# Triangles of an attention applied to the exponentials on VectorE, with a reworked front and contiguous weight blocks

### What does this kernel compute?

```python
# per batch element: x (2048, 1024) f32; 16 heads of 64, 4 KV groups
h = rmsnorm(x, norm_w)
proj = h @ w_in                      # 1024 x 9776
h_a, b_a, c_a, z_a, q, k_c, v_c, k_s, v_s, k_w, v_w, g_nsa, z_b, g_mix = split(proj)
y_a = (b_a * causal_conv3(c_a * h_a) * silu(z_a)) @ w_proj_a
# three branches, ALiBi slopes, each a masked softmax:
#   compressed: 127 blocks of 32 keys (stride 16), through a small MLP
#   selected:   the 8 best blocks of 64 keys by compressed importance, causal
#   window:     0 <= t - key < 512
o = sum over branches of gate * softmax(q k - slope * dist, masked) v
y_b = (o * silu(z_b)) @ w_proj_b
mixed = sigmoid(g_mix[0]) * y_a + sigmoid(g_mix[1]) * y_b
out = rmsnorm(x + mixed @ w_out, final_norm_w)
```

### What does the change do?

The triangles leave TensorE, except in the steps of head 0 of group 0: VectorE takes the minimum of the exponentials and a constant tile (3e38 where kept, 0 where masked) in place, and the values matmuls of such a step wait for that. The values run three steps behind the scores instead of two. VectorE's loop is shifted by one step, and the three taps of the convolution are spread over steps. O_st gets a third buffer. In the front, half of the transposed tiles are evicted by VectorE instead of ScalarE, six query projections move between the key/value blocks, and the first keys' and values' projections move behind it, into the compression and the first attention steps. The weights are laid out on the host so that each block is contiguous, loads are ordered anew, gates are computed before the compression, and the tail has four x buffers.

```diff
+    c["cap"] = np.stack([np.where(k <= t, 3e38, 0.0), np.where(k > t, 3e38, 0.0)], 1).astype(np.float32)
...
-    by_seg = {-1: []}
-    by_seg[-1] += [("kc", p, tg) for tg in range(4) for p in range(4)]
-    by_seg[-1] += [("Q", tg, h) for tg in range(3) for h in range(2)]
-    by_seg[-1] += [(kind, 0, tg) for tg in range(4) for kind in "KV"]
+    by_seg = {-2: [], -1: [(kind, 0, tg) for tg in range(4) for kind in "KV"]}
+    for tg in range(4):
+        by_seg[-2] += [("kc", p, tg) for p in range(4)]
+        by_seg[-2] += [("Q", tg, h) for h in range(2)] if tg < 3 else []
...
+def _masked_late(s):
+
+
+    return s.kind != "c" and not (s.g == 0 and s.hl == 0) and any(p.r >= 0 or (s.kind == "w" and p.r + 4 >= 0 and p.r + 4 <= 3) for p in s.pieces)
+
+
+LATE = [s.n for s in STEPS if _masked_late(s)]
+LATE_AT = {n: i + 1 for i, n in enumerate(LATE)}
...
+TAPS = {}
+for _j in DENSE:
+    if _j.kind == "c":
+        for _k in range(3):
+            TAPS.setdefault(min(_j.n + 1 + _k, JOB["b", _j.a, _j.b].n), []).append((_j, _k))
...
+    O_sts.append(nc.alloc_sbuf_tensor_at("s_O_st2", [128, 3, 4, 4, 65], F32, offset=base + at_F))
...
-        for _ in dense:
-            pass
+            if tg < 3:
+
+                for _ in range(16):
+                    next(dense)
...
+        if s.n >= 3:
+
+            tensor.wait_ge(s_exp, s.n - 2)
...
-                up = p.r >= 0
-                lo = s.kind == "w" and 0 <= p.r + 4 <= 3
+                up = p.r >= 0 and s.n not in LATE_AT
+                lo = s.kind == "w" and 0 <= p.r + 4 <= 3 and s.n not in LATE_AT
...
+        if s.n in LATE_AT:
+            tensor.wait_ge(s_cap, LATE_AT[s.n])
+        else:
+            tensor.wait_ge(s_exp, s.n + 1)
...
-            if s.kind == "w" and s.first and s.hl == 0 and s.tg == 0:
-                tensor.wait_ge(s_k, 8 * (s.g + 1))
-                tensor.wait_ge(s_v, 4 * (s.g + 1))
+            if s.kind == "w" and s.first and s.hl == 0:
+                tensor.wait_ge(s_k, 8 * s.g + 2 * s.tg + 2)
+                tensor.wait_ge(s_v, 4 * s.g + s.tg + 1)
             pe_scores(s)
-            for _ in range(QUOTA[s.n]):
+            for _ in range(QUOTA[s.n] - (16 if s.n == 0 else 0)):
                 next(dense)
-            if s.n >= 2:
-                pe_pv(STEPS[s.n - 2])
+            if s.n >= 3:
+                pe_pv(STEPS[s.n - 3])
+        pe_pv(STEPS[-3])
...
+        scalar.copy(hT[:, :, tt * 128:(tt + 1) * 128], psbf(0).rearrange("p (k t) -> p k t", k=8)).then_inc(s_hTe, 1)
...
+    def dve_hT(tt):
+        vector.wait_ge(s_xT, tt + 1)
+        vector.tensor_copy(hT[:, :, tt * 128:(tt + 1) * 128], psbf(1).rearrange("p (k t) -> p k t", k=8)).then_inc(s_hTo, 1)
...
+    def dve_cap(s):
+
+        P = Pbs[s.n % 4]
+        vector.wait_ge(s_exp, s.n + 1)
+        rs = [p.r for p in s.pieces]
+        if len(rs) == 1:
+
+            which, at = (0, 0) if rs[0] >= 0 else (1, 384)
+            vector.tensor_tensor(P[:, at:at + 128], P[:, at:at + 128], cap[:, which, :], op=ALU.min).then_inc(s_cap, 1)
+        elif rs[0] < 0:
+
+            at = s.pieces[1].off - 128
+            vector.tensor_tensor(P[:, at:at + 256].rearrange("p (b q) -> p b q", b=2), P[:, at:at + 256].rearrange("p (b q) -> p b q", b=2),
+                                 cap[:, ::-1, :], op=ALU.min).then_inc(s_cap, 1)
+        else:
+            both = P[:, :].rearrange("p (b q) -> p b q", b=4)[:, 0:4:3, :]
+            vector.tensor_tensor(both, both, cap[:, 0, :].unsqueeze(1).to_broadcast([128, 2, 128]), op=ALU.min).then_inc(s_cap, 1)
...
-        for n in range(2, N_STEPS + 2):
+        vector.wait_ge(l_cap, 16)
+        for n in range(1, N_STEPS + 3):
+            if n - 1 in LATE_AT:
+                dve_cap(STEPS[n - 1])
             while pos < len(DENSE) and DENSE[pos].n <= n - 1:
                 dve_job(DENSE[pos])
                 pos += 1
-            s = STEPS[n - 2]
+            if n < 3:
+                continue
+            s = STEPS[n - 3]
             if s.kind == "c":
                 dve_cmp(s)
             elif s.last:
                 dve_unit(s)
+            for j, k in TAPS.get(n, ()):
+                dve_tap(j, k)
...
+        gpsimd.dma_start(out=wa[i % 4][:, :, :], in_=dr["w_att"][i]).then_inc(l_wa[i % 4], 16)
...
+        gpsimd.wait_ge(l_x[0], 16)
+        for i in range(3):
+            load_wa(i)
...
+        gpsimd.wait_ge(s_xn, 8)
+        gpsimd.dma_start(out=wgn[:, :, :], in_=dr["w_gn"]).then_inc(l_gn, 16)
+        for tile, name in ((pek, "pe_k"), (pev, "pe_v"), (w1k, "w1k"), (w1v, "w1v"), (w2k, "w2k"), (w2v, "w2v")):
+            gpsimd.dma_start(out=tile[...], in_=dr[name]).then_inc(l_cw1, 16)
+        load_wa(3)
+        load_conv(0)
...
+        pool_combine(15)
         gpsimd.wait_ge(s_job, JOB["b", 7, 3].k + 1)
-        for i in range(7, 11):
+        gpsimd.wait_ge(s_S, N_STEPS)
+        gpsimd.wait_ge(s_pv, N_STEPS)
+        gpsimd.wait_ge(s_ob, 64)
+        for i in range(8, 16):
```

More of the change, by code:

```diff
@@ L97 @@
 CONV_UNITS = [0, 2, 2, 3, 0, 2, 2, 3, 0, 2, 2, 3, 1, 3, 3, 4]
-O_CONV = {"h": O_HA, "c": O_C, "a": O_ZA, "b": O_B}
 CONV_KINDS = "hcab"
+WA_BLOCKS = ["KC", "VC", ("Q", 0), ("KV", 0), ("Z", 0)]
+for _g in range(1, NG):
+    WA_BLOCKS += [("KV", _g), ("Q", _g), ("Z", _g)]
 def _plan_steps():
@@ L177, in _plan_jobs @@
             given[-1] = total
[L178 to L181, removed]
+        quota += [g1 - g0 for g0, g1 in zip([0] + given, given)]
         done = 0
@@ L184, in _plan_jobs @@
             done += _parts(kind)
-            at = -1 if seg < 0 else steps[[x >= done for x in given].index(True)].n
-            n_front = len(by_seg[-1])
+            at = -1 if seg == -2 else steps[[x >= done for x in given].index(True)].n
+            n_front = len(by_seg[-2])
             k = len(out)
-            slot = 2 + k % 4 if seg < 0 else 6 + (k - n_front) % 2
+            slot = 2 + k % 4 if seg == -2 else 6 + (k - n_front) % 2
             out.append(Job(k, seg, kind, a, b, count.get(kind, 0), at, slot))
@@ L196 @@
 N_STEPS = len(STEPS)
+def _masked_late(s):
+    return s.kind != "c" and not (s.g == 0 and s.hl == 0) and any(p.r >= 0 or (s.kind == "w" and p.r + 4 >= 0 and p.r + 4 <= 3) for p in s.pieces)
+LATE = [s.n for s in STEPS if _masked_late(s)]
+LATE_AT = {n: i + 1 for i, n in enumerate(LATE)}
 JOBS, QUOTA = _plan_jobs(SEGS)
-FRONT = [j for j in JOBS if j.seg < 0]
-DENSE = [j for j in JOBS if j.seg >= 0]
+FRONT = [j for j in JOBS if j.seg == -2]
+DENSE = [j for j in JOBS if j.seg > -2]
 JOB = {(j.kind, j.a, j.b): j for j in JOBS}
+TAPS = {}
[3 more added lines that the diff above has]
+            TAPS.setdefault(min(_j.n + 1 + _k, JOB["b", _j.a, _j.b].n), []).append((_j, _k))
 TAIL = [(half, cp, 2 * half + i, 2 * cp + e) for half in range(2) for cp in range(4) for i in range(2) for e in range(2)]
@@ L254, in build_nc @@
     tri = ar("tri", [128, 2, 128], BF16)
+    cap = ar("cap", [128, 2, 128], BF16)
     gates = ar("gates", [128, 16, 48], F32)
@@ L320, in build_nc @@
     place["at"] += 2 * 4096
-    xr = [ar("xr%d" % i, [128, D], F32) for i in range(3)]
+    xr = [ar("xr%d" % i, [128, D], F32) for i in range(4)]
     fnw = ar("fnw", [128, D], F32)
@@ L332, in build_nc @@
     sem = nc.alloc_semaphore
-    l_id, l_cst, l_kcvc, l_aug, l_cw1, l_gn, l_nw, l_fnw = [sem("ld_" + n) for n in ("ident", "cst", "kcvc", "kaug", "w1", "wgn", "nw", "fnw")]
+    l_id, l_cap, l_cst, l_kcvc, l_aug, l_cw1, l_gn, l_nw, l_fnw = [sem("ld_" + n) for n in ("ident", "cap", "cst", "kcvc", "kaug", "w1", "wgn", "nw", "fnw")]
     l_x = [sem("ld_x%d" % i) for i in range(NX)]
@@ L341, in build_nc @@
     l_b = [sem("ld_b%d" % i) for i in range(2)]
-    l_xr = [sem("ld_xr%d" % i) for i in range(3)]
+    l_xr = [sem("ld_xr%d" % i) for i in range(4)]
     t_a = [sem("st_a%d" % i) for i in range(3)]
@@ L346, in build_nc @@
     s_zero, s_cw = sem("zero_rows"), sem("conv_w_half")
-    s_ms, s_rt, s_rs, s_xn, s_xT, s_hT = [sem(n) for n in ("meansq", "rms", "rrms", "xn", "xT", "hT")]
+    s_ms, s_rt, s_rs, s_xn, s_xT, s_hTe, s_hTo = [sem(n) for n in ("meansq", "rms", "rrms", "xn", "xT", "hT_even", "hT_odd")]
     s_gn, s_gat = sem("gn_mm"), sem("gates")
@@ L353, in build_nc @@
     s_pb, s_pbe, s_cm, s_hid, s_c2, s_kcv = [sem(n) for n in ("pebias_mm", "pebias", "cmp_mm", "cmp_hid", "cmp2_mm", "KCVC")]
-    s_S, s_exp, s_pv, s_O = [sem(n) for n in ("scores", "exp", "pv", "O_unit")]
+    s_S, s_exp, s_cap, s_pv, s_O = [sem(n) for n in ("scores", "exp", "exp_capped", "pv", "O_unit")]
     s_oc, s_r1, s_r2, s_ci, s_im = [sem(n) for n in ("O_cmp", "csum", "crecip", "cimp", "impacc")]
@@ L360, in build_nc @@
     s_po, s_xadd, s_fs, s_fq, s_fr, s_fo = [sem(n) for n in ("out_mm", "resid", "fmeansq", "frms", "frrms", "fout")]
[L363 to L370, removed]
+    wa_at = {name: (i % 4, i // 4 + 1) for i, name in enumerate(WA_BLOCKS)}
     def wa_last_job(i):
-        name = wa_blocks[i]
+        name = WA_BLOCKS[i]
         if name == "KC":
```

(153 more changed lines are left out.)

92 lines of the change are left out of this document (23 added, 69 removed).

### What does the profiler show before the change?

The page is one execution under the profiler, slowest core; times in us unless marked ns, Lnnn a source line. Parts: engine busy times, 40 slices in busy tenths (PEclk is TensorE's granted clock), DMA queues, the critical chain, the costliest instruction groups (busy, mean ns, idle before and its releaser), DMA issues.

```text
span 1191.0 us, 28371 instructions; the slowest of 8 cores (1183.7 to 1191.0 us)
## 1 busy us (share of the span) xinstructions
PE 1113.3 (93%) x9864; PEld 648.6 (54%) x9864; DVE 555.2 (47%) x1196; ACT 689.9 (58%) x1316; POOL 319.9 (27%) x349
## 2 busy tenths in 40 slices
PE   2698899999999999999999999999998999999996
PEld 1347566665666665566666565666553444444442
DVE  2533455444455453545554446565532333543236
ACT  4852576777767777767777765677772111331123
POOL 3311151332263604165234026451507000000000
PEclk9899799999999999999999999999999999999998
DMA  9985040004420040325030008504209932630006
GB/s 236 192 87 55 9 52 25 7 21 46 56 34 15 15 57 6 35 33 68 21 42 21 10 21 89 87 10 51 81 24 151 186 62 71 225 129 1 1 1 230
DMA packets 117782, 76.18 MB, mean 64 GB/s; under 512 B 63117, under 2 KB 110989, under 8 KB 117645
## 3 DMA queue, kind: packets, MB, share of 16 engines
q0 software_dynamic: 88656, 27.42, 23.6%
q1 hardware_dynamic: 28989, 46.95, 12.2%
HBM read 84.98 MB, written 16.78 MB: 85 GB/s over the span
## 4 chain that ended last, share of the span: by engine, by line
PE 82%; ACT 5%; DMA 4%; issue 4%; DVE 4%; SPq 1%; POOL 0%; DVEq 0%; ACTq 0%; POOLq 0%
PE psb L469 18%; PE psb L649 17%; PE psb L545 14%; PE psb L422 9%; PE psb L571 8%; PE psb L443 4%; PE psb L622 3%; PE psb L431 2%; PE psb L548 2%; DMA s_tb<-scr_b 2%; DMA s_xt<-x 1%; PE psb L535 1%; DMA s_xr<-x 1%; PE psb L565 1%; ACT s_Pb L743 1%
## 5 line engine op out<-in xcount | busy, mean ns | idle before, releaser
L743 ACT ACTIVATE s_Pb<-psb 128x512 bf16<-128x512 f32 (+1 forms) x864 | 461.6, 578 | 185.4 <-PE psb L548 101.7
L469 PE MATMUL psb<-s_hT,s_wc 128*128 128x512 bf16 x1024 | 263.4, 380 | 7.0 <-DVE s_Q L814 2.2
L571 PEld LDWEIGHTS psb<-s_V,s_Pb 128*128 128x128 bf16 x3296 | 196.8, 98 | 126.8 <-issue 17.4
L571 PE MATMUL psb<-s_V,s_Pb 128*128 128x65 bf16 x3296 | 241.6, 194 | 5.6 <-ACT s_Pb L743 4.0
L545 PE MATMUL psb<-s_Q,s_KS 128*128 128x512 bf16 (+3 forms) x640 | 207.7, 348 | 1.7 <-DVE s_Q L814 1.7
L1043 POOL TENSOR_TENSOR s_prod<-s_O_st,s_coef 128x768 f32<-128x768 f32 x64 | 95.9, 1499 | 326.6 <-DVE s_coef L913 326.6
L422 PE MATMUL psb<-s_hT,s_wa 128*128 128x512 bf16 x512 | 135.2, 401 | 18.4 <-ACT s_hT L673 17.0
L469 PEld LDWEIGHTS psb<-s_hT,s_wc 128*128 128x128 bf16 x1024 | 94.4, 98 | 94.9 <-issue 12.5
L649 PE MATMUL psb<-s_hT,s_wt 128*128 128x512 bf16 x512 | 121.1, 379 | 2.1 <-DVE s_O_st L902 2.1
L545 PE MATMUL psb<-s_Q,s_KW 96*128 96x512 bf16 x448 | 118.5, 303 | 2.5 <-DVE s_V L810 2.5
L902 DVE COPY s_O_st<-psb 128x260 f32<-128x260 f32 x128 | 54.6, 426 | 137.7 <-PE psb L571 129.8
(11 more groups left out here) (124 smaller groups left out, 1437.7 us busy)
## 6 DMA issues: line engine op xcount, KB each, us to landing
s_xt<-x SPq DMA_DIRECT2D x16, 512.0 KB, 18.2
s_wc<-w_in POOLq DMA_DIRECT2D x32, 256.0 KB, 7.7
s_xr<-x SPq DMA_DIRECT2D x16, 512.0 KB, 4.9
out<-s_os SPq DMA_DIRECT2D x16, 512.0 KB, 3.3
s_wa<-w_in POOLq DMA_DIRECT2D x10, 512.0 KB, 8.1
scr_a<-s_oas SPq DMA_DIRECT2D x32, 128.0 KB, 1.8
scr_b<-s_obs SPq DMA_DIRECT2D x16, 256.0 KB, 2.4
s_wt<-w_in POOLq DMA_DIRECT2D x8, 512.0 KB, 22.0
```

Of the source, the lines that this page charges most:

```text
L469: mm = tensor.matmul(bank[:, :], wc[s][:, k, :], hT[:, k, tcols(j.b)], start=(k == 0), stop=(k == 7))
L571: mm = tensor.matmul(acc[:, i * 65:(i + 1) * 65], P[:, at:at + 128], V2s[s.g % 2][:, p.kt, vb, :], start=(s.first and p.off == 0 and i == ...
L743: scalar.activation(P[:, 0:s.width], bank[:, 0:s.width], AF.Exp).then_inc(s_exp, 1)
```

### What were the times without the change?

| what | value |
|---|---|
| median of 3 runs | 1190.8 us |
| profiled execution, its own time | 1192.0 us |
| its span | 1191.0 us (cores: 1183.7 to 1191.0 us) |
| TensorE (PE) busy | 1113.3 us, 93% |
| VectorE (DVE) busy | 555.2 us, 47% |
| ScalarE (ACT) busy | 689.9 us, 58% |
| GpSimd (POOL) busy | 319.9 us, 27% |
| chain that ended last, share of PE | 82% |
| DMA queue of GpSimd, packets | 88656 |
| exponentials (L743) | 864 of 578 ns each, 461.6 us |
| values matmuls (L571) | 3296 of 128x65 |

### What was expected?

TensorE was taken to bound the attention: 1190.8 us, less 37 for the triangles, plus 6 for unhidden minimums and ScalarE, less 12 for the front, gave 1147.8 us; predicted 1148 us, range 1128 to 1166 us.

### Did it help?

The edit cost 2.2% of the run time.

The changed kernel took 1214.5 us (median of 4 runs, 1213.85 to 1228.05) beside 1190.8 us for the kernel before: a ratio of 1.0225, 95% interval 1.0136 to 1.0314. It is slower, by 1.4% to 3.1%, where 1148 us had been forecast. Runs in which the cores of one die showed a clearly lower clock are left out of the times and ratios of this document, all but the one of 1228.05 us, without which the ratio is 1.0196.

A forecast was written before the change was run, and what follows sets the result against it.

The forecast's parts named there:

- Step one: Attention: TensorE, busy 98.49 of 100 us, sets the end; 660 triangle matmuls of 56 ns leave it, 37 us less.
- Step two: Attention: 450 minimums at even 0.3 us each, 135 us, lift VectorE from 47% to about 66%.
- Step three: Attention: with values three steps behind, a minimum has about 2.2 us, so most are hidden; 6 us charged, ScalarE's holding included.
- The front and the tail: Front: 12 us saved through evictions moved to VectorE, filler work and contiguous weight loads; tail: nothing taken.
- the clock after the compression: Front: clock 0.72 for 20 us loses 5.6 us; earlier gates and key projections as filler may save most of it.
- The strongest way to the other side: Attention: VectorE, working in order, holds TensorE up 0.15 us in each of 450 steps, 68 us, giving 1210 us; slower: 0.04.

### Why was the prediction wrong?

The main cause of the outcome: the triangles were moved to VectorE, whose minimum reads two tensors from SBUF, and such an instruction stands still while an instruction of GpSimd's combine runs. The 450 minimums took 187 us instead of the 110 us they take when GpSimd is nearly idle, VectorE fell behind, and TensorE waited 62 us for minimums. With GpSimd's combine cut to a few columns the kernel took 1171.7 us instead of 1214.5, while the same cut without minimums was worth only 2 us (1159 to 1157). The Trainium skill, "SBUF — State Buffer", section "Who interferes with whom", says that VectorE and GpSimd share a pair of ports, and that a VectorE instruction with two SBUF inputs contends with a GpSimd instruction that reads SBUF, one fully blocking until the other is done. The trace agrees: a minimum that started 0.12 us after a 1.47 us GpSimd product took 1.50 us, and VectorE's instructions of the same kernel with an input in PSUM never stretched (128x260 evictions: 413 to 432 ns in 128 of them; 128x512 sums of a PSUM and an SBUF tile: 676 to 693 ns).

The second cause costs a little less and needs no GpSimd: minimums of normal length come too late, because VectorE takes them in its own order and the steps are short. With the combine cut short TensorE still waited 35 us for minimums.

The whole way from before to after, each step a kernel that was timed:

| kernel | us | step |
|---|---|---|
| before | 1190.8 | |
| changed, all triangles on TensorE | 1159 | -32 |
| changed, no triangles in 15 of 16 steps that had them | 1140.6 | -18 |
| changed, minimums on VectorE, GpSimd nearly idle | 1171.7 | +31 |
| changed, as it is | 1214.5 | +43 |

Since the short combine is worth 2 us by itself, the minimums cost 74 us in all, some 33 with GpSimd nearly idle and some 41 through it.

Point by point:

- Step one: TensorE bounds the attention, and 660 triangle matmuls of 56 ns leave it, 37 us. The count held (9864 to 9204 matmuls) and the price is that of the stream, but the gain was half: leaving the triangles out altogether gave 18 us. Compared with the triangles on TensorE, its busy time fell by 29 us, its idle time rose by 12, in many small waits, and its mean clock was 0.992 instead of 0.997. ScalarE, which was to hold TensorE back at 80%, was at 75% and added 2.6 us of waits.
- Step two: 450 minimums of 0.3 us at most, 135 us, lift VectorE to about 66%. As a price of the instruction alone this was high: 0.22 us for 128x128 and 0.29 us for 128x256, 110 us in all. In place they took 187 us, with single ones of up to 1.59 us, and between 300 and 700 us VectorE was busy 70%. The price was read from an instruction that happened to meet no GpSimd instruction (292 ns), where the trace of the kernel before had a hint: the convolution taps, two SBUF inputs as well, had a median of 752 ns and means of 918 and 860.
- Step three: most minimums are hidden, since a lag of three steps gives each about 2.2 us; 6 us were charged for those that are not and for ScalarE together. This is the step that failed. 2.2 us is about three mean steps. A step without projection matmuls is 0.34 us in the timeline (scores 0.22, values 0.12), so three of them give 1.0 us, in which the exponential (0.58 us), whatever stands ahead in VectorE's queue with its own waits, and the minimum must be done. Instead of being hidden, the minimums cost 74 us, and the 19 us of triangles that gave nothing come on top. With minimums in the selected branch only, 180 of the 450, and held by GpSimd for no more than 7 to 9 us in all, the kernel took 1178.5 us against 1159, and TensorE waited 23 us for them.
- The front and the tail: 12 us were forecast, and with the triangles on TensorE the changed kernel was 31 us faster than before (ratio 0.9744). The front gave 18 us, the tail 9, for which nothing had been taken, and the attention 7; its lag, taps, buffer and the clock at its start were not told apart. The forecast had counted on the clock after the compression, and that came true: 1.00 from 120 to 140 us, where it had been 0.72 (with 0.91 instead of 1.00 from 100 to 120 us). From 20 to 60 us it rose too, from 0.88 to 1.00. The direction was right and the size too small; it hid part of the loss.
- The strongest way to the other side was named: VectorE in order, 450 steps held up by 0.15 us each, 68 us, 1210 us in all. The 74 us over 450 are 0.16 us each, but the sum came near by luck as well: it took 37 us for the triangles, which gave 18, and 12 for front and tail, which with the attention's 7 us gave 32, and the two errors cancel. It named the queue and not GpSimd, and was given a chance of 4%, though the trace of before could have shown half of its condition: GpSimd busy a third of the time in the attention, and VectorE instructions whose mean lay a seventh to a fifth above their median.
- The waits are only where TensorE pays. In the changed kernel it waited for minimums, 62 us. With as many minimums on VectorE but nothing waiting for them, and the triangles on TensorE, the kernel took 1207.6 us: late evictions of the projection banks held TensorE instead. Its minimums took 218 us and not 187, so that how much of the changed kernel's loss would stay if only the wait went is not shown.

### What carries over to other kernels?

Before work is moved to an engine with time to spare, look at what runs beside it: compare least, median and greatest duration of its instructions with two SBUF inputs, and if the greatest is the least plus one GpSimd instruction, count the new work at that price in those stretches. Count slack in the shortest steps of the schedule, not in the mean one, and from where the new instruction stands in its engine's queue. Saved time on the bounding engine is worth only what its other waits and its clock let through, and one kernel with the work left out altogether gives that ceiling.

### What did the runs show of the hardware that was not expected?

- A VectorE instruction with two SBUF inputs is held for as long as a GpSimd instruction that reads SBUF: 128x256 minimums took 275 to 1587 ns in the changed kernel and 277 to 409 ns with the short combine. The tensor_scalar of the convolution (one SBUF tensor, f32) was held too: 535 to 1812 ns, and 536 to 654 ns with the short combine.
- A 128x128 minimum in bf16 takes 0.22 us and a 128x256 one 0.28 us where nothing holds them, also where the constant is read with its two blocks in reverse order.
- TensorE's granted clock was lower in places where it waited, and not in all. In the last groups, where GpSimd combined and TensorE was busy 15.16 of 20 us, the clock was 0.76, near an even mix of its two levels; from 341 to 360 us, busy 15.94 of 19 us, it was 1.00. The cores' mean was 0.979 to 0.987 in the changed kernel's profiled run, 0.993 to 0.996 with the short combine and 0.996 to 0.999 with the triangles on TensorE. The same 9204 matmuls kept TensorE busy for 1097.5 us in the changed kernel and 1078.1 us with the short combine. So a part of the loss against the triangles on TensorE is this clock, by an estimate from the slowest cores' means (0.981 and 0.996) at most 1.5% or some 18 us. The row of the changed kernel:

```profile
800.00:820.00 20.00, 15.16 (x117) 7.79 (x115) 15.17 (x32) 9.12 (x17) 13.32 (x14) 0.76 0.03 9
```
